# Decay attention in a hybrid encoder layer: one filler list over all heads, logits three blocks ahead, output banks drained one by one

## What was changed

All filler pieces of the eight heads form one list that is dealt out over the 320 blocks of a sequence. The logits product and the exponential of a block are put three blocks ahead of its value products, in place of two. The division is split: the first output bank is drained at key block 4 qb + 1, the second at 4 qb + 3, each with its own reciprocal, and the wait for the second bank stands before the third value product of a query block's first key block. The transpose stands right behind the second drain. A filler product takes that bank of 5 to 7 whose last user stands earliest in the list of steps, in place of the next in turn.

```diff
--- before.py
+++ after.py
@@ -28,6 +28,7 @@
 V_STEP = 130
 V_END = 8 * NT * V_STEP
 BOUNDARY_SHARE = 3.0
+AHEAD = 3
 SCALE_FOX = 1.0 / math.sqrt(128.0)
 SCALE_XA = 1.0 / 16.0
 GATE_OFF = {"fox": OFF_GB, "conv": OFF_GA, "xa": OFF_GC}
@@ -120,7 +121,7 @@
     return units[11 * h:11 * (h + 1)] if h < 7 else units[77:]
 
 
-def fox_filler(b, h):
+def fox_filler(b):
 
 
     out = []
@@ -132,34 +133,33 @@
         for late, what in behind:
             due.setdefault(len(out) - 1 + late, []).extend(what)
 
-    conv = conv_units(h)
-    kq = [(which, T) for T in range(4) for which in (0, 1)] if h < 7 else []
-    total = len(conv) + len(kq)
-    kq_at = [(2 * i + 1) * total // (2 * len(kq)) for i in range(len(kq))]
-    for n in range(total):
-        if n in kq_at:
-            which, T = kq.pop(0)
-            k = ("kq", b, h + 1, which, T)
-            if which == 0:
-
-                add(k, [(0, [("sq", k), ("kqn", k)]), (2, [("ss", k), ("rln", k), ("rs", k)])])
+    for h in range(8):
+        conv = conv_units(h)
+        kq = [(which, T) for T in range(4) for which in (0, 1)] if h < 7 else []
+        total = len(conv) + len(kq)
+        kq_at = [(2 * i + 1) * total // (2 * len(kq)) for i in range(len(kq))]
+        for n in range(total):
+            if n in kq_at:
+                which, T = kq.pop(0)
+                k = ("kq", b, h + 1, which, T)
+                if which == 0:
+                    add(k, [(0, [("sq", k), ("kqn", k)]), (2, [("ss", k), ("rln", k), ("rs", k)])])
+                else:
+                    add(k, [(0, [("sq", k)]), (2, [("ss", k), ("rln", k)]), (3, [("rs", k), ("kqn", k)])])
+                continue
+            what, f, T = conv.pop(0)
+            k = (b, f, T)
+            if what == "cc":
+                add(("cc",) + k, [(0, [("ccev", k)])])
+            elif what == "cv":
+                taps = [("tap2", k)], [("tap1", k)], [("tap0", k)]
+                if n + 1 in kq_at:
+                    behind = [(1, taps[0]), (2, taps[1]), (3, taps[2])]
+                else:
+                    behind = [(1, taps[0] + taps[1]), (2, taps[2])]
+                add(("cv",) + k, [(0, [("uhead", k), ("umul", k)])] + behind)
             else:
-                add(k, [(0, [("sq", k)]), (2, [("ss", k), ("rln", k)]), (3, [("rs", k), ("kqn", k)])])
-            continue
-        what, f, T = conv.pop(0)
-        k = (b, f, T)
-        if what == "cc":
-            add(("cc",) + k, [(0, [("ccev", k)])])
-        elif what == "cv":
-
-            taps = [("tap2", k)], [("tap1", k)], [("tap0", k)]
-            if n + 1 in kq_at:
-                behind = [(1, taps[0]), (2, taps[1]), (3, taps[2])]
-            else:
-                behind = [(1, taps[0] + taps[1]), (2, taps[2])]
-            add(("cv",) + k, [(0, [("uhead", k), ("umul", k)])] + behind)
-        else:
-            add(("cb",) + k, [(0, [("yconv", k)])])
+                add(("cb",) + k, [(0, [("yconv", k)])])
     for n in sorted(due):
         if n < len(out):
 
@@ -171,28 +171,27 @@
 
 def order_fox(b):
     seq = [(h, i) for h in range(8) for i in range(len(FOX_BLOCKS))]
-    out = [[("qk", (b, 0, 0)), ("exp", (b, 0, 0)), ("qk", (b, 0, 1)), ("exp", (b, 0, 1))]]
-    late = []
-    for h in range(8):
-        filler = fox_filler(b, h)
-        share = [BOUNDARY_SHARE if j == 4 * qb + 3 else 1.0 for qb, j in FOX_BLOCKS]
-        total, so_far, given = sum(share), 0.0, 0
-        for i, (qb, j) in enumerate(FOX_BLOCKS):
-            chunk = [("pv", (b, h, i))] + (late.pop(0) if late else [])
-            if j == 4 * qb + 3:
-                k = (b, h, qb)
-                chunk += [("orec", k), ("onorm", k + (0,)), ("onorm", k + (1,))]
-                late = [[("ytr", k)]]
-            n = h * len(FOX_BLOCKS) + i + 2
-            if n < len(seq):
-                chunk += [("qk", (b,) + seq[n]), ("exp", (b,) + seq[n])]
-            so_far += share[i]
-            upto = round(len(filler) * so_far / total)
-            for piece in filler[given:upto]:
-                chunk += piece
-            given = upto
-            out.append(chunk)
-    return out + late
+    out = [[step for n in range(AHEAD) for step in (("qk", (b,) + seq[n]), ("exp", (b,) + seq[n]))]]
+    filler = fox_filler(b)
+    share = [BOUNDARY_SHARE if FOX_BLOCKS[i][1] == 4 * FOX_BLOCKS[i][0] + 3 else 1.0 for h, i in seq]
+    total, so_far, given = sum(share), 0.0, 0
+    for n, (h, i) in enumerate(seq):
+        qb, j = FOX_BLOCKS[i]
+        chunk = [("pv", (b, h, i))]
+        for half in range(2):
+            if j == 4 * qb + 2 * half + 1:
+                chunk += [("orec", (b, h, qb, half)), ("onorm", (b, h, qb, half))]
+        if j == 4 * qb + 3:
+            chunk.append(("ytr", (b, h, qb)))
+        if n + AHEAD < len(seq):
+            chunk += [("qk", (b,) + seq[n + AHEAD]), ("exp", (b,) + seq[n + AHEAD])]
+        so_far += share[n]
+        upto = round(len(filler) * so_far / total)
+        for piece in filler[given:upto]:
+            chunk += piece
+        given = upto
+        out.append(chunk)
+    return out
 
 
 def order_merge(b, name):
@@ -480,6 +479,13 @@
         turn[name] = turn.get(name, -1) + 1
         return of[turn[name] % len(of)]
 
+    stands_at = {step: n for n, step in enumerate(steps)}
+
+    def soonest_free(of):
+
+
+        return min(of, key=lambda at: stands_at[users[("bank", at)]] if ("bank", at) in users else -1)
+
     TR = 7
     mm_frees = {"v": lambda k: ("vev0", k[1:3]) if k[3] == 0 else ("vev1", k[1:3]),
                 "kq": lambda k: ("kqn", k), "mk": lambda k: ("kqn", k), "xq": lambda k: ("kqn", k),
@@ -502,7 +508,8 @@
             if k not in begun:
 
                 ring = mm_ring["mk"] if k[0] == "xq" and first_slot(k) else mm_ring.get(k[0], ("P", (0, 1, 2, 3)))
-                take(("mm", k), "bank", next_of(*ring), mm_frees[k[0]](k))
+                at_ = soonest_free(ring[1]) if ring is G_RING else next_of(*ring)
+                take(("mm", k), "bank", at_, mm_frees[k[0]](k))
                 begun.add(k)
         elif kind == "ss":
             ring = {"kq": ("S", (0, 1, 2)), "mk": ("mss", (6,)), "xq": ("mss", (6,)) if first_slot(k) else XA_RING}[k[0]]
@@ -549,8 +556,8 @@
             take(step, "tmp", next_of("tmp23", (2, 3)), ("yxa", k + (1,)))
         elif kind == "lfadd":
             take(step, "tmp", 5, ("bias", k))
-        elif kind == "orec":
-            take(step, "tmp", next_of("tmp45", (4, 5)), ("ytr", k))
+        elif kind == "orec" and k[3] == 0:
+            take(step, "tmp", next_of("tmp45", (4, 5)), ("ytr", k[:3]))
         elif kind == "gsig":
             take(step, "tmp", next_of("tmpg", (2, 3, 4, 5)), ("gmul", k) if k[0] == "fox" else ("madd", k))
         elif kind == "ccev":
@@ -579,7 +586,7 @@
     ytr_count = [0] * 2
     for kind, k in steps:
         if kind == "ytr":
-            s = place[("orec", k)] - 4
+            s = place[("orec", k + (0,))] - 4
             ytr_count[s] += 16
             ytr_value[k] = (s, ytr_count[s])
 
@@ -712,7 +719,7 @@
 
         def yq_tile(k):
 
-            t = tmps[place[("orec", k)]]
+            t = tmps[place[("orec", k + (0,))]]
             return t[:, 0:256].bitcast(BF16), t[:, 256:260]
 
         def chunk_tile(c):
@@ -1048,13 +1055,12 @@
                     b, h, i = k
                     qb, j = FOX_BLOCKS[i]
                     p = pbs[place[("exp", k)]]
-                    if j == 0 and before[("pv2", k)]:
-                        e.wait_ge(*at(*before[("pv2", k)]))
                     e.wait_ge(*at("exp", k))
                     e.wait_ge(*at("vones", b))
                     e.wait_ge(*at("vev1", (b, j)))
                     for q in range(max(j - 4 * qb, 0), 4):
-
+                        if j == 0 and q == 2 and before[("pv2", k)]:
+                            e.wait_ge(*at(*before[("pv2", k)]))
                         m = nc.tensor.matmul(o_block(q), lhsT=p[:, q * 128:(q + 1) * 128], rhs=V_tile(h, j),
                                              start=(j == 0 and q % 2 == 0), stop=(j == 4 * qb + q),
                                              skip_group_check=True)
@@ -1338,17 +1344,17 @@
                                                    in1=tmps[place[r]][:, 0:n], op0=ALU.mult, op1=ALU.mult).then_inc(
                         sem["kqn"], 1)
                 elif kind == "orec":
-                    b, h, qb = k
-                    e.wait_ge(*at("pv", (b, h, FOX_BLOCKS.index((qb, 4 * qb + 3)))))
+                    b, h, qb, half = k
+                    e.wait_ge(*at("pv", (b, h, FOX_BLOCKS.index((qb, 4 * qb + 2 * half + 1)))))
                     if free:
                         e.wait_ge(*(turned(free[1]) if free[0] == "ytr" else at(*free)))
-                    rec = yq_tile(k)[1]
-                    nc.vector.reciprocal(out=rec[:, 0:2], in_=o_pair(0)[:, :, 128])
-                    nc.vector.reciprocal(out=rec[:, 2:4], in_=o_pair(1)[:, :, 128]).then_inc(sem["orec"], 1)
```

(5 more changed lines are left out.)

## The computation

```python
D_MODEL, BATCH, SEQ, N_MEM = 1024, 16, 2048, 256
FOX_HEAD_DIM, FOX_HEADS, XA_HEADS, CONV_WIDTH = 128, 8, 4, 3
D_FF = 2816
...
        h = rms_norm(x, norm1_g[l])
        z = h @ w_in[l]
        (cb, cc, cv, fq, fk, fv, xq, ga, gb, gc, ff) = split_cols(z)
        y_conv = short_gated_conv(cb, cc, cv, conv_w[l], conv_b[l])   # cb * (conv3(cc * cv) + conv_b)
        fq = rms_norm(fq.reshape(b, s, FOX_HEADS, FOX_HEAD_DIM), fox_q_g[l])
        fk = rms_norm(fk.reshape(b, s, FOX_HEADS, FOX_HEAD_DIM), fox_k_g[l])
        log_f = jax.nn.log_sigmoid(ff.astype(jnp.float32) + fox_f_bias[l].astype(jnp.float32))
        y_fox = forgetting_attention(fq, fk, fv, log_f)
...
        merged = (jax.nn.sigmoid(ga) * (y_conv @ w_br_conv[l])
                  + jax.nn.sigmoid(gb) * (y_fox @ w_br_fox[l])
                  + jax.nn.sigmoid(gc) * (y_xa @ w_br_xa[l]))
        x = x + merged @ w_o[l]
        h2 = rms_norm(x, norm2_g[l])
        gu = h2 @ w_ffn_in[l]
        x = x + (jax.nn.silu(gu[..., :D_FF]) * gu[..., D_FF:]) @ w_ffn_out[l]
```

```python
        logits = jnp.einsum('bhqd,bhkd->bhqk', qb, kh, preferred_element_type=jnp.float32) * scale
        logits = logits + cb[..., None] - c[:, :, None, :]
        mask = q_pos[:, None] >= k_pos[None, :]
        p = jax.nn.softmax(jnp.where(mask, logits, -jnp.inf), axis=-1).astype(vh.dtype)
        return jnp.einsum('bhqk,bhkd->bhqd', p, vh)
```

## Baseline

| | us |
|---|---|
| time before, three runs | 2990.9, 3303.1, 3278.8 |
| time of the profiled execution | 2993.6 |
| its span, slowest core (core 5) | 2992.1 |
| spans of the 8 cores | 2976.7 to 2992.1 |
| TensorE busy (core 5) | 2899.9 (97%) |
| ScalarE busy | 1284.3 (43%) |
| VectorE busy | 998.6 (33%) |
| GpSimd busy | 210.0 (7%) |

### Profiler output for the unedited kernel

How to read it: one execution, slowest core, us unless ns; L and a number is a source line. 1 busy time by engine, 2 the same in 40 slices (tenths; PEclk the granted TensorE clock), 3 DMA queues, 4 the chain that set the end, 5 groups by cost and what they waited for, 6 DMA issues and landing times.

```text
span 2992.1 us, 45915 instructions; the slowest of 8 cores (2976.7 to 2992.1 us)
## 1 busy us (share of the span) xinstructions
PE 2899.9 (97%) x15938; PEld 1405.0 (47%) x15938; DVE 998.6 (33%) x1658; ACT 1284.3 (43%) x2194; POOL 210.0 (7%) x303
## 2 busy tenths in 40 slices
PE   6999999999999999899999999999999999999999
PEld 3455555444444444344445555554444444444444
DVE  3334344223344422123213343442333444221111
ACT  5577776233561432134116777761426514310110
POOL 1211000001000000000000000000010000000000
PEclk9999999999999999999999999999999999999999
DMA  8899402547223535566561312114552226444223
GB/s 175 88 120 128 53 12 33 63 67 84 36 36 43 197 113 138 166 172 139 136 109 22 46 26 33 25 25 65 79 70 29 50 34 218 119 125 159 100 81 102
DMA packets 273102, 262.87 MB, mean 88 GB/s; under 512 B 78410, under 2 KB 226032, under 8 KB 272880
## 3 DMA queue, kind: packets, MB, share of 16 engines
q0 software_dynamic: 169648, 153.65, 31.8%
q1 hardware_dynamic: 102304, 105.93, 13.4%
q10 hardware_dynamic: 928, 0.35, 0.1%
HBM read 293.99 MB, written 50.86 MB: 115 GB/s over the span
## 4 chain that ended last, share of the span: by engine, by line
PE 92%; DMA 2%; issue 2%; ACT 2%; DVE 1%; DVEq 0%; POOL 0%; ACTq 0%; POOLq 0%; SPq 0%
PE bank L981 74%; PE bank_tr L981 5%; PE bank L1058 4%; PE bank L1041 4%; PE bank L894 3%; DMA W<-w_br_conv 1%; DMA W<-w_in 1%; DMA W<-w_fo 1%; PE bank_tr L894 1%; ACT tmp L1177 0%; ACT pb L1187 0%; PE bank L1045 0%; PE bank_tr L1008 0%; DVE tmp L1352 0%; DVE R L1337 0%
## 5 line engine op out<-in xcount | busy, mean ns | idle before, releaser
L981 PE MATMUL bank<-R,W 128*128 128x512 bf16 x4416 | 1040.3, 379 | 10.8 <-DVE R L1337 4.5
L981 PEld LDWEIGHTS bank<-R,W 128*128 128x128 bf16 x4416 | 424.7, 98 | 496.7 <-issue 19.6
L1187 ACT ACTIVATE pb<-bank,bias_all,key_scale 128x512 bf16<-128x512 f32 (+3 forms) x640 | 445.1, 712 | 200.3 <-PE bank L1041 121.4
L981 PE MATMUL bank<-VYC,W 128*128 128x512 bf16 (+1 forms) x1600 | 363.0, 370 | 1.4 <-DMA W<-w_br_conv 1.2
L981 PE MATMUL bank<-R,VYC 128*128 128x512 bf16 x1472 | 330.0, 380 | 0.0
L1227 ACT ACTIVATE tmp<-bank 128x512 f32<-128x512 f32 x176 | 104.9, 597 | 473.5 <-PE bank L981 473.2
L1193 ACT ACTIVATE tmp<-bank 128x512 f32<-128x512 f32 x192 | 114.5, 597 | 437.3 <-PE bank L981 437.0
L1442 DVE TENSOR_TENSOR VYC<-bank,tmp 128x512 bf16<-128x512 f32 x176 | 121.7, 692 | 476.2 <-PE bank L981 402.4
L1058 PE MATMUL bank<-VYC,pb 128*128 128x129 bf16 x2176 | 227.9, 220 | 25.4 <-DVE tmp L1352 20.7
L1058 PEld LDWEIGHTS bank<-VYC,pb 128*128 128x128 bf16 x2176 | 169.1, 98 | 162.1 <-issue 58.9
L981 PEld LDWEIGHTS bank<-VYC,W 128*128 128x128 bf16 x1600 | 156.2, 98 | 178.9 <-issue 4.1
(11 more groups left out here) (137 smaller groups left out, 2411.6 us busy)
## 6 DMA issues: line engine op xcount, KB each, us to landing
W<-w_in POOLq DMA_DIRECT2D x62, 512.0 KB, 8.1
xt<-x SPq DMA_DIRECT2D x52, 512.0 KB, 6.0
Q<-out SPq DMA_DIRECT2D x64, 256.0 KB, 3.3
out<-Q SPq DMA_DIRECT2D x64, 256.0 KB, 3.1
VYC<-w_fg POOLq DMA_DIRECT2D x24, 512.0 KB, 6.5
W<-w_fu POOLq DMA_DIRECT2D x22, 512.0 KB, 5.1
VYC<-w_fu POOLq DMA_DIRECT2D x22, 512.0 KB, 4.0
W<-w_fo POOLq DMA_DIRECT2D x22, 512.0 KB, 4.6
```

The source lines that it names most:

```text
L981: m = nc.tensor.matmul(out, lhsT=l, rhs=r, start=(i == 0), stop=(i == len(pairs) - 1))
L1187: act(out=pbs[place[step]][:, c0:512], in_=bank[place[("qk", k)]][:, c0:512], func=AF.Exp, scale=key_scales(h, j // 4)[:, j % 4:j % 4 + 1] ...
```

## Measured

Run time went down by 1.1%.

The changed kernel takes 2955.6 us (median; 2953.7, 2954.6, 2956.5 and 2957.8 in four executions, against 2986.2 and 2990.9 before). The ratio to the kernel before is 0.989, with a 95% interval of 0.9866 to 0.9914: 1.1% faster, and within 2%.

What follows compares the result with a forecast made beforehand. TensorE, busy for 2899.9 of 2992.1 us, was taken to bound the kernel, so only its idle time could be won: 18 + 5 + 2 - 2 = 23 us off 2993.6 us, about 2970 us, between 2955 and 2991 us.

Steps and rivals of the forecast that it cites:

- under one per cent: Whole kernel: the forecast gain, from the profiled 2993.6 us to about 2970 us; chance 0.93 for within 2%.
- the sum: Whole kernel: 18 for the drain, 5 for bank choice, 2 for exponentials, less 2 for sums of squares: 23 us saved.
- its base, 2993.6 us: Whole kernel: the profiled execution's time, from which the forecast took 23 us off.
- The rows that were said to shrink: TensorE's waits: output banks 20.7 us, normalized key or query 5.1 and 3.6 us, exponentials 3.8 us.
- the wait for exponentials: Attention: exponentials cost TensorE 3.8 us, of which one more block of lead saves perhaps 2.
- a whole exponential, 87 us: Logits banks, strongest case for slower: all 112 sums wait 0.78 us each, ending at about 3056 us; slower by over 2%: 0.04.
- 2 were allowed: Logits banks: 112 sums of squares share the ring, each behind an exponential one block newer, mostly done; 2 us lost.
- ScalarE's spare time in the windows: 70 us attention windows: ScalarE has some 19 us to spare in each.
- 64.9 us of 70: Attention windows: TensorE is busy for 64.9 to 68.8 us of 70, so idle is a few per cent.
- changes only rounding at the head boundaries: zero: Filler dealing in attention: one list for all heads was forecast to save nothing.
- 18 us for the drain: First value product of a query block: splitting the drain saves about 18 of 20.7 us waiting for output banks.
- 5 for the bank choice: Products waiting for a normalized key or query: taking the bank freed soonest saves about 5 of 8.7 us.

## Afterwards

### Why the prediction was right on the verdict and wrong on where the time came from

**The main cause.** TensorE was the limit, and what the change gave back is time in which it stood still in the two attention stages: 39.5 us of stalls before, 11.2 us after, 28 of the 33 us that 1.1% makes. The stages, from the first to the last value product of both sequences, got 28.9 us shorter. Two parts suffice for nearly all of it, and need each other: the filler dealt out as one list over all heads, and the products that take the bank freed soonest. With only these two in the kernel the stages got 25.6 us shorter; with the list alone 5.2 us, with the bank choice alone 0.5 us.

**Right.** TensorE bounds the kernel and only its idle time can be won; the change is within 2%, though 1.1% and not "under one per cent"; the time of 2955.6 us lies at the lower edge of the range of 2955 to 2991 us, 14 us below the 2970 that was forecast. About 10 us of that are gain that the sum did not have (23 us against 33), and 5 us are its base, 2993.6 us, where the two times before that the ratio uses are 2986.2 and 2990.9. The rows that were said to shrink did, and the wait for exponentials fell by 1.4 us where 2 were forecast. That a lead of three over three banks could cost each of the 112 sums of squares a whole exponential, 87 us, did not come: with the lead of three alone no sum of squares waits, and logits wait for a bank for 0.8 us in sum. In the changed kernel the sums do stall, for 5.8 us where 2 were allowed, but 4.7 us of stalls of this kind are there with the one list and a lead of two: the sums wait for ScalarE's square, not for an exponential, at boundaries with three pieces. ScalarE's spare time in the windows was read as some 19 us in each; it was 19.9 and 17.1, and nothing hangs on it. The "64.9 us of 70" that TensorE was busy is in part not attention: 9.7 us of that window lie ahead of the first value product.

**The step that failed: the one filler list "changes only rounding at the head boundaries: zero".** The rounding decided how many filler pieces stand between the last value product of a query block and the first of the next. Dealt by head, 6 of 62 such boundaries had no piece and stalled for 12.1 us in sum, 8 had one (3.1 us), 22 had two (12.1 us), and the 26 with three had none. Dealt as one list every boundary has two or three; the value products' stalls fell from 27.4 to 8.6 us with that alone. The dealing acts in two ways. It sets how much work TensorE has at the boundary, and it moves VectorE's other work away from the division: before, the division began 1.5 to 2.1 us after the last value product at the 22 boundaries with two pieces, where a normalization was in the block ahead of it, and with the one list 0.4 us after at all 14 with two pieces, none of which stalls. Forecast as zero, the list is worth 5.2 us alone, and with it in place the bank choice is worth 20.4 us more, not 0.5.

**The second step that failed: adding the waits up, 18 us for the drain, 5 for the bank choice.** The bank choice alone took away all 12.0 us of the filler products' stalls, and the value products' stalls rose from 27.4 to 39.0 us: VectorE's normalization stood ahead of the division in its queue, and both held TensorE in turn. At the boundaries with two pieces the division began as late as before, 1.5 to 2.1 us after the last value product, while TensorE reached the value products sooner. Only a kernel whose boundaries have enough filler keeps what the choice wins. With every other part of the change in place, banks given in turn made the stages 18.9 us longer. The split drain is worth 14.3 us alone, less than the 18 forecast, and 2.0 us when taken out of the changed kernel, which is within the spread of the cores: it covers the same stalls as the list does.

**The third: the size of a wait was read from its idle time.** The row of value products waiting for the division showed 20.7 us; their stalls, start to start, were 27.4 us, and those of filler products 12.0 where the rows had 8.7, of which 7.5 lie in the stages. A 512-column matmul has 0.38 us in the rows but the next one starts 0.22 us after it, so each stall hides its first 0.16 us, and a stall shorter than that shows none. Term by term the value products' stalls fell by 22.0 us where 18 and 2 for exponentials were forecast, the filler products' by 12.0 where 5 were, and the others rose by 5.7 where 2 were allowed: 28.3 us in place of the sum's 23. The Trainium skill, page "Perfetto Trace Analysis", section "Identifying the Most-Contended Engine", holds that TensorE's busy share is not a good measure of how close a kernel is to its limit, because pipelined instructions look smaller in the trace. The trace before agrees with the first half: of 39.5 us of stalls in the attention stages the idle rows of the same waits show 28.3 us there (20.8, 4.5 and 3.0 on that core). It differs in the second: a matmul looks longer in the rows, 0.38 us, than the 0.22 us after which the next one starts.

**What lay outside.** The slowest core's span fell by 37 us and the median core's by about 30. In the profiled execution before, two cores had a wait of about 10 us for a feed-forward weight and ended 10 us behind the others; whether the change had any part in its absence after was not tried.

### What to carry to other kernels

Before adding up an engine's waits, ask which of them stand on one backlog of a second engine: such waits are one wait, seen in several places, and taking one away hands its time to the next. Where filler is dealt out by rounding, look at each boundary that must be covered, not at the average share, and at two things: how much work the waiting engine has there, and what stands in the other engine's queue ahead of what it waits for. Before, the boundaries with fewer than three pieces held all the stalls of the division; with the one list, 14 boundaries with two pieces had none and 6 with three had 7.6 us, because the convolution's work came first on VectorE. Test parts of a change both alone and taken out: a part worth 14.3 us alone was worth 2.0 in company, and one worth 0.5 us alone was worth 18.9.

### What the runs showed of the hardware that was not expected

The engine's idle time in the rows understates a stall by the part that lies under the modelled end of the matmul before: 0.38 us of duration against 0.22 us of spacing for 512 columns, and 0.22 us against 0.055 us for 129. The Trainium skill, page "Perfetto Trace Analysis", section "Matmuls", has independent groups of matmuls rotate through different PSUM banks so that one group's reading overlaps the next one's products. Here rotating was not enough: over the same three banks, a fixed turn left 23.6 us of stalls in filler products and the choice of the bank freed soonest left none.
